# Splitting each level of a bidirectional gated scan by direction: seven two-sided levels become fourteen one-sided ones

### What does this kernel compute?

```python
def step(S, inp):
    qb, kb, vb, lf = inp
    b = jnp.cumsum(lf, axis=-2)
    diff = b[..., :, None, :] - b[..., None, :, :]
    decay = jnp.where(causal, jnp.exp(jnp.where(causal, diff, 0.0)), 0.0)
    scores = jnp.einsum('bhtd,bhtsd,bhsd->bhts', qb, decay, kb)
    o = jnp.einsum('bhts,bhsv->bhtv', scores, vb) + jnp.einsum('bhtd,bhdv->bhtv', qb * jnp.exp(b), S)
    ...

def _hgrn_bidir(q, v, lf_f, k_f, lf_b, k_b, s_f, s_b):
    o_f, s_f = _hgrn_chunk_scan(q, k_f, v, lf_f, s_f)
    rev = lambda a: jnp.flip(a, axis=1)
    o_b, s_b = _hgrn_chunk_scan(rev(q), rev(k_b), rev(v), rev(lf_b), s_b)
    return o_f + rev(o_b), s_f, s_b
```

### Which lines change?

Each of the seven levels is split into one for the forward and one for the backward direction. A half level's buffer holds 1024 columns instead of 2048: keys in one half of each block, queries in the other. The same buffer is the matmul's stationary side, whole, and its moving side, of which only the 64 query columns of each chunk are read. There are four buffers instead of two, VectorE copies one level later, and one fill step follows each half level instead of two each level. The masks grow from 8 to 15. The buffer of the diagonal's summed keys becomes the first of the four.

```diff
@@ -105,7 +105,7 @@
 
         NF = 52700
         A = ctx.enter_context(nc.sbuf_tensor("arena", [128, NF], F32))
-        LM = ctx.enter_context(nc.sbuf_tensor("lmask", [128, 8 * 128], U8))
+        LM = ctx.enter_context(nc.sbuf_tensor("lmask", [128, 15 * 128], U8))
         PS = ctx.enter_context(nc.psum_tensor("ps", [128, 8, 512], F32))
         stages = []
 
@@ -273,7 +273,7 @@
         top[0] = U0 + 7232
         LAT = take(2176)
         take(1024)
-        LMF = A[:, U0 + 4160:U0 + 5184]
+        LMF = A[:, U0 + 4160:U0 + 6080]
         s_x = [sem(f"s_x{i}") for i in range(4)]
         s_par, s_cst, s_lat, s_lm = [sem(n) for n in ("s_par", "s_cst", "s_lat", "s_lm")]
         n1 = stage("norm1")
@@ -1455,8 +1455,7 @@
         top[0] = Z
         PTf = take(1024)
         QFB = [take(1024) for _ in range(2)]
-        WL = [(A[:, o:o + 2048], A[:, o:o + 1024], A[:, o + 1024:o + 2048]) for o in (top[0], Z + 1024)]
-        take(2048)
+        WL = [take(1024) for _ in range(2)] + QFB
         STx = take(64)
         STf = A[:, TFo + 3072:TFo + 7168]
         O3 = TF.rearrange("p (i n) -> p i n", i=4)
@@ -1654,7 +1653,7 @@
                     else:
                         n -= 1
 
-        LEVELS = (64, 32, 16, 8, 4, 2, 1)
+        LEVELS = [(dr, w) for dr in range(2) for w in (64, 32, 16, 8, 4, 2, 1)]
         ALLSTEPS = 10 ** 6
 
         def sides(ap, w):
@@ -1713,26 +1712,28 @@
             t.wait_ge(*st.V.at("st", 1, 1, 3))
             for hp in range(2):
                 def blend(lv):
-                    _, K, T = WL[lv % 2]
+                    dr, w = LEVELS[lv]
+                    W = sides(WL[lv % 4], w)[:, :, 1 - dr, :]
                     t.wait_ge(*st.V.at("wk", hp, lv))
                     for h in range(2):
                         b = bank(t, (0, 1, 2, 3, 4, 5), st.V, "set", hp, lv, h)
                         for c in range(4):
                             o = 512 * h + 128 * c
-                            x = t.matmul(PS[:, b, 128 * c:128 * c + 128], K[:, o:o + 128], T[:, o:o + 128], start=True, stop=True)
+                            x = t.matmul(PS[:, b, 64 * c:64 * c + 64].rearrange("p (n t) -> p n t", t=w), WL[lv % 4][:, o:o + 128],
+                                         sides(WL[lv % 4][:, o:o + 128], w)[:, :, 1 - dr, :], start=True, stop=True)
                         x.then_inc(*st.P.step("bl", hp, lv, h))
-                for lv in range(7):
+                for lv in range(14):
                     if lv:
                         blend(lv - 1)
-                    fill(2)
-                blend(6)
+                    fill(1)
+                blend(13)
                 t.wait_ge(*st.V.at("dsum", hp))
                 q2 = Q[:, 1024 * hp:1024 * hp + 1024]
                 for h in range(2):
                     b = bank(t, (0, 1, 2, 3, 4, 5), st.V, "dg", hp, h)
                     for c in range(4):
                         o = 512 * h + 128 * c
-                        x = t.matmul(PS[:, b, 128 * c:128 * c + 128], QFB[0][:, o:o + 128], q2[:, o:o + 128], start=True, stop=True)
+                        x = t.matmul(PS[:, b, 128 * c:128 * c + 128], WL[0][:, o:o + 128], q2[:, o:o + 128], start=True, stop=True)
                     x.then_inc(*st.P.step("dg", hp, h))
                 t.wait_ge(*st.V.at("dg", hp, 1))
                 t.wait_ge(*st.V.at("qf", hp))
@@ -1808,11 +1809,10 @@
                         a.activation(KDT[h % 2][:, 0:n], PS[:, held(st.A, "kt", part, dr, h), 0:n], ACT.Copy
                                      ).then_inc(*st.A.step("kt", part, dr, h))
             for hp in range(2):
-                for lv in range(7):
-                    both = WL[lv % 2][0]
+                for lv in range(14):
                     a.wait_ge(*st.V.at("wd", hp, lv))
-                    a.activation(both, both, ACT.Exp).then_inc(*st.A.step("we", hp, lv))
-                    fill(2)
+                    a.activation(WL[lv % 4], WL[lv % 4], ACT.Exp).then_inc(*st.A.step("we", hp, lv))
+                    fill(1)
                 a.wait_ge(*st.P.at("dg", hp, 1))
                 for j, B in enumerate((BF, BB)):
                     a.activation(QFB[j], B[:, 1024 * hp:1024 * hp + 1024], ACT.Exp).then_inc(*st.A.step("qf", hp))
@@ -1911,39 +1911,38 @@
                 st.V.own(v).memset(PTf, 0.0).then_inc(*st.V.step())
 
                 def weigh(lv):
-                    _, K, T = WL[lv % 2]
-                    Kw = sides(K, LEVELS[lv])
+                    dr, w = LEVELS[lv]
+                    Wb, Kb, Qb = sides(WL[lv % 4], w), sides(kd2[dr], w), sides(q2, w)
                     v.wait_ge(*st.A.at("we", hp, lv))
-                    for dr in range(2):
-                        v.tensor_tensor(Kw[:, :, dr, :], Kw[:, :, dr, :], sides(kd2[dr], LEVELS[lv])[:, :, dr, :], ALU.mult
-                                        ).then_inc(*st.V.step())
-                    v.tensor_tensor(T, T, q2, ALU.mult).then_inc(*st.V.step("wk", hp, lv))
+                    v.tensor_tensor(Wb[:, :, dr, :], Wb[:, :, dr, :], Kb[:, :, dr, :], ALU.mult).then_inc(*st.V.step())
+                    v.tensor_tensor(Wb[:, :, 1 - dr, :], Wb[:, :, 1 - dr, :], Qb[:, :, 1 - dr, :], ALU.mult).then_inc(*st.V.step("wk", hp, lv))
 
                 def settle(lv):
-                    m = LM[:, 128 * lv:128 * lv + 128].unsqueeze(1).broadcast_to([128, 4, 128])
+                    dr, w = LEVELS[lv]
+                    m = sides(LM[:, 128 * lv:128 * lv + 128], w)[:, :, 1 - dr, :].unsqueeze(1).broadcast_to([128, 4, 64 // w, w])
                     for h in range(2):
+                        o4 = P3[:, h, :, :].rearrange("p c (n s t) -> p c n s t", s=2, t=w)[:, :, :, 1 - dr, :]
+                        d4 = PS[:, held(st.V, "set", hp, lv, h), 0:256].rearrange("p (c n t) -> p c n t", c=4, t=w)
                         v.wait_ge(*st.P.at("bl", hp, lv, h))
-                        st.V.own(v).copy_predicated(P3[:, h, :, :], m, c3(PS[:, held(st.V, "set", hp, lv, h), :])
-                                                    ).then_inc(*st.V.step("set", hp, lv, h))
-                for lv, w in enumerate(LEVELS):
-                    Kw, Tw = [sides(x, w) for x in WL[lv % 2][1:]]
+                        st.V.own(v).copy_predicated(o4, m, d4).then_inc(*st.V.step("set", hp, lv, h))
+                for lv, (dr, w) in enumerate(LEVELS):
+                    Wb, Bb = sides(WL[lv % 4], w), sides(b2[dr], w)
                     nb = 1024 // (2 * w)
-                    if lv > 1:
-                        v.wait_ge(*st.P.at("bl", hp, lv - 2, 1))
-                    for dr in range(2):
-                        Bb = sides(b2[dr], w)
-                        ref = (Bb[:, :, 0, w - 1:w] if dr == 0 else Bb[:, :, 1, 0:1]).broadcast_to([128, nb, w])
-                        v.tensor_tensor(Kw[:, :, dr, :], ref, Bb[:, :, dr, :], ALU.subtract).then_inc(*st.V.step())
-                        v.tensor_tensor(Tw[:, :, 1 - dr, :], Bb[:, :, 1 - dr, :], ref, ALU.subtract).then_inc(*st.V.step("wd", hp, lv))
+                    ref = (Bb[:, :, 0, w - 1:w] if dr == 0 else Bb[:, :, 1, 0:1]).broadcast_to([128, nb, w])
+                    if lv > 3:
+                        v.wait_ge(*st.P.at("bl", hp, lv - 4, 1))
+                    v.tensor_tensor(Wb[:, :, dr, :], ref, Bb[:, :, dr, :], ALU.subtract).then_inc(*st.V.step())
+                    v.tensor_tensor(Wb[:, :, 1 - dr, :], Bb[:, :, 1 - dr, :], ref, ALU.subtract).then_inc(*st.V.step("wd", hp, lv))
                     if lv:
                         weigh(lv - 1)
-                    if lv > 1:
-                        settle(lv - 2)
-                weigh(6)
-                settle(5)
-                v.tensor_tensor(QFB[0], kd2[0], kd2[1], ALU.add).then_inc(*st.V.step("dsum", hp))
-                settle(6)
-                m = LM[:, 128 * 7:128 * 8].unsqueeze(1).broadcast_to([128, 4, 128])
+                    if lv > 2:
+                        settle(lv - 3)
+                weigh(13)
+                settle(11)
+                settle(12)
+                v.tensor_tensor(WL[0], kd2[0], kd2[1], ALU.add).then_inc(*st.V.step("dsum", hp))
+                settle(13)
+                m = LM[:, 128 * 14:128 * 15].unsqueeze(1).broadcast_to([128, 4, 128])
                 for h in range(2):
                     v.wait_ge(*st.P.at("dg", hp, h))
                     st.V.own(v).copy_predicated(P3[:, h, :, :], m, c3(PS[:, held(st.V, "dg", hp, h), :])).then_inc(*st.V.step("dg", hp, h))
@@ -3006,12 +3005,13 @@
     put("sin2", np.sin(a2))
     put("one", np.ones((128, 128), f))
     s, t = p[:, None], p[None, :]
-    m = np.zeros((8, 128, 128), f)
+    m = np.zeros((15, 128, 128), f)
     for i, w in enumerate((64, 32, 16, 8, 4, 2, 1)):
         blk = s // (2 * w) == t // (2 * w)
-        m[i] = blk & ((s % (2 * w) < w) != (t % (2 * w) < w))
-    m[7] = s == t
-    return c, np.ascontiguousarray(m.transpose(1, 0, 2).reshape(128, 8 * 128))
+        m[i] = blk & (s % (2 * w) < w) & (t % (2 * w) >= w)
```

(3 more changed lines are left out.)

### What does the profiler show before the change?

How to read it: one execution, slowest core, us unless ns; L and a number is a source line. 1 busy time by engine, 2 the same in 40 slices (tenths; PEclk the granted TensorE clock), 3 DMA queues, 4 the chain that set the end, 5 groups by cost and what they waited for, 6 DMA issues and landing times.

```text
span 4135.5 us, 32035 instructions
## 1 busy us (share of the span) xinstructions
PE 3448.0 (83%) x10366; PEld 1725.6 (42%) x10366; DVE 2123.8 (51%) x4564; ACT 905.2 (22%) x1862; POOL 1404.6 (34%) x1337
## 2 busy tenths in 40 slices
PE   8468998999998889979899975569787777787787
PEld 4344544444454454545544564224332323322322
DVE  0567424422004366756525338965687887444443
ACT  1224412010014123632211223011221222111111
POOL 0214410000000004700001013443677777777775
PEclk9667999999999999979999988789999899999999
DMA  3010021434221121211212256766899999999997
GB/s 143 21 51 1 1 102 51 163 125 160 95 89 41 66 87 69 93 62 61 92 61 82 106 188 216 262 238 206 329 385 372 335 381 389 367 409 408 368 409 313
DMA packets 171908, 764.63 MB, mean 185 GB/s; under 512 B 19256, under 2 KB 19256, under 8 KB 160224
## 3 DMA queue, kind: packets, MB, share of 16 engines
q0 software_dynamic: 157904, 580.06, 37.3%
q1 hardware_dynamic: 13824, 182.51, 12.0%
q10 hardware_dynamic: 16, 0.02, 0.0%
HBM read 743.62 MB, written 18.89 MB: 184 GB/s over the span
## 4 chain that ended last, share of the span: by engine, by line
PE 48%; DVE 15%; POOL 9%; DMA 8%; issue 6%; ACT 3%; POOLq 0%; DVEq 0%; ACTq 0%
PE ps L252 14%; PE ps L258 12%; POOL arena L2753 9%; DMA arena<-in_pu,arena 6%; PE ps L1416 5%; PE ps L1346 5%; DVE arena L2783 5%; PE ps L2706 3%; PE ps L220 2%; DMA arena<-in_pv,arena 2%; PE ps L1722 1%; PE ps L1710 1%; PE ps L786 1%; PE ps L1031 1%; PE ps L2331 1%
## 5 line engine op out<-in xcount | busy, mean ns | idle before, releaser
L2706 PE MATMUL ps<-arena 128*128 128x512 f32 x2048 | 1000.5, 629 | 324.4 <-DMA arena<-in_pv,arena 161.5
L2783 DVE CUSTOM_DVE_ANT_0 arena<-arena 128x1024 f32<-128x1024 f32 x512 | 623.4, 1221 | 378.0 <-DMA arena<-in_pu,arena 376.7
L252 PE MATMUL ps<-arena 128*128 128x512 f32 (+1 forms) x1768 | 758.4, 589 | 31.9 <-ACT arena L2272 24.4
L2706 PEld LDWEIGHTS ps<-arena 128*128 128x128 f32 x2048 | 377.6, 197 | 928.1 <-issue 512.2
L2753 POOL DMA_INDIRECT arena<-in_pu,arena x512 | 542.1, 1059 | 378.6 <-issue 81.9
L2753 POOL DMA_INDIRECT arena<-in_pv,arena x512 | 538.5, 1052 | 194.6 <-issue 108.8
L258 PE MATMUL ps<-arena 128*128 128x512 f32 (+2 forms) x1408 | 531.8, 538 | 3.3 <-DVE arena L1144 0.9
L252 PEld LDWEIGHTS ps<-arena 128*128 128x128 f32 x1768 | 338.7, 193 | 437.4 <-issue 432.1
L258 PEld LDWEIGHTS ps<-arena 128*128 128x128 f32 x1408 | 268.5, 191 | 262.8 <-issue 218.3
L220 PE MATMUL ps<-arena 128*128 128x128 f32 x1046 | 193.2, 320 | 202.7 <-ACT arena L812 49.1
L2722 ACT ACTIVATE arena<-arena 128x128 f32<-128x128 f32 x512 | 191.5, 396 | 562.4 <-PE ps L2706 516.3
(11 more groups left out here) (342 smaller groups left out, 3253.9 us busy)
## 6 DMA issues: line engine op xcount, KB each, us to landing
arena<-in_w_in SPq DMA_DIRECT2D x27, 2048.0 KB, 8.8
arena<-in_w_ada SPq DMA_DIRECT2D x12, 2048.0 KB, 8.3
arena<-in_w_ff_in SPq DMA_DIRECT2D x8, 2048.0 KB, 12.8
arena<-in_w_ff_out SPq DMA_DIRECT2D x8, 2048.0 KB, 12.8
arena<-in_w_pq SPq DMA_DIRECT2D x8, 2048.0 KB, 9.3
aside<-arena POOLq DMA_DIRECT2D x20, 512.0 KB, 5.1
arena<-in_w_at SPq DMA_DIRECT2D x4, 2048.0 KB, 8.4
arena<-in_w_o SPq DMA_DIRECT2D x4, 2048.0 KB, 8.7
```

Of the source, the lines that this page charges most:

```text
L252: x = t.matmul(PS[:, b, 0:n], hT[:, k, i * 128:(i + 1) * 128], w[:, k, :], start=k == 0, stop=k == nk - 1)
L2706: x = t.matmul(PS[:, b + c, :], DG[n % 4], row(f)[:, 512 * c:512 * c + 512], start=j == 0, stop=j == 127)
L2783: v.tensor_tensor_reduce(row(f), row(f), TT[i], 1.0, 0.0, ALU.mult, ALU.add, DOT[i % 2][:, j:j + 1]).then_inc(*pe.V.step("dot", 128 * i + j))
```

### How fast was the old version?

| | |
|---|---|
| median of 3 runs | 4138.45 us (4137.33 to 4154.68) |
| the profiled execution | 4137.33 us |
| its span | 4135.5 us |
| TensorE matmul, busy | 3448.0 us (83%) |
| TensorE weight load, busy | 1725.6 us (42%) |
| VectorE, busy | 2123.8 us (51%) |
| ScalarE, busy | 905.2 us (22%) |
| GpSimd, busy | 1404.6 us (34%) |
| granted TensorE clock, mean | 0.93 |

### What did the forecast say?

TensorE was taken to set the pace where the change acts. Doubled blend matmuls +42.7 us, shorter drains and pair ends -8 us, larger mask about 0: sum +35 us, forecast 4173 us, range 4150 to 4186.

### Did it help?

The kernel now needs 1.1% more time.

| | before | after |
|---|---|---|
| median of 5 runs each | 4142.63 us (4137.33 to 4154.68) | 4190.44 us (4182.25 to 4193.11) |
| ratio | | 1.0114, 95% interval 1.0095 to 1.0134 |

What follows compares the result with a forecast made beforehand.

Steps and rivals of the forecast that it cites:

- TensorE decides: First head pair of a group: TensorE sets the pace, busy 60.65 of 61.80 us, VectorE 44.79.
- a blend costs its weight loads: Blend matmuls: columns are hidden behind the loads, so 64 cost what 128 do, 1.78 us more per level TensorE bounds.
- the 2-column matmuls: Sign from the trace before: 15 weight loads for matmuls of 2 columns took 1.75 us, as long as for 128 columns.
- 42.7 us: Levels covered by fill work in two groups: 24 levels x 1.78 us of added blend time, all on the path.
- the 8 us given back: Ends of head pairs in both groups: shorter drain and pair ends were to return 8 us in all.
- half levels with four buffers shorten the end of a pair: Estimated savings: 3 us in each second pair's drain, where fill has run out, and 1 us at each first pair's end.
- VectorE's work was taken as unchanged: Scan levels: VectorE's elements stay about equal, only in halves; no size was given for any added time.
- the larger mask: Mask loaded and converted early, beside the projections: cost about 0.

### Why was the prediction wrong in size and right in direction?

The prediction was 4173 us (4150 to 4186), a chance of 0.82 for slower; the kernel took 4190.44 us. The slowdown was forecast at 35 us and measured at about 48. Of the 17.4 us between the two totals 4.2 are the starting point: the forecast counted from 4138.45 us, the median of three runs of the kernel before, and five runs gave 4142.63.

**Right: TensorE decides while other work (the fill) runs between the blends, and a blend costs its weight loads.** A blend is the matmuls of one level of the scan's scores, and the change makes two half levels, one for each direction, out of each level. The forecast took the 2-column matmuls elsewhere in the kernel, whose loads were as dense as those of 128 columns, as a sign that halving the columns saves nothing. After the change 15 loads still take 1.75 us, 16 matmul instructions of 64 columns 1.73 us on the chain where 16 of 128 columns took 1.78, and a level went from 8.65 to 10.44 us. The kernel before, 4145.23 us beside these runs, took 4189.37 us with each blend matmul issued twice at full columns, as much as the change. With half of the blend's matmuls left out, the changed kernel took 4152.82 us. With all of them kept and only the stationary side cut from 128 to 64 columns it took 4165.82 us, and a blend 1.07 us instead of 1.73. So the main cause of the outcome is the doubled number of blend matmuls, each of which pays for a full 128-column load. The forecast put this at 42.7 us; measured were 12.8 and 12.4 us in the first head pairs of the two groups and 8.8 us twice in the filled parts of the second pairs, 42.8 in all.

The Trainium skill, on the page "TensorE: Matmul & The Clock Gate", section "LDWEIGHTS (loading the stationary operand)", has the load's time go by the number of weight columns; by its formula 128 columns are an estimated 107 ns and 64 columns 53 ns. The trace agrees in the spacing of the loads, at a granted clock of 0.99 to 1.00: 15 loads that overlap in 1.75 us are some 111 ns from one to the next, and with 64 weight columns 16 loads in 1.01 us are some 58 ns apart. It differs in the single load, recorded with a median of 192 and 137 ns, and at the lower clock, where the blend's instructions come every 222 ns in the drain; there the measurement decides.

**Wrong: the 8 us given back.** The other work that fills TensorE's time between blends runs out before the last levels of a group's second head pair; the time from there to the end of VectorE's last products is called the drain here. The step that failed is that half levels with four buffers shorten the end of a pair: 3 us for each second pair, 1 us for each first. No row stood behind these two estimates, and VectorE's work was taken as unchanged because its elements are. The drains, 19.9 us before, became 4.8 and 5.1 us longer, and the first pairs gained nothing (12.8 and 12.4 us more, against 7 x 1.78 = 12.5 for their blends alone). Where 8 us were to be given back, 10 were added: a swing of 18 us in the profile, more than the 13 us by which the slowdown was missed. The levels grew by 52.7 us in the profile and the medians by 48; the scan started 3.4 us earlier in that profile, and the rest of the difference stays open. Two things lie behind the longer drains:

- The masked copies do not halve. A copy of 512 elements took 0.730 us before; one of 256 takes 0.455 to 0.733 us, by level. In the view of one line, before and after (duration in ns, min/median/max):

```profile
L1926 DVE COPY_PREDICATED arena<-lmask,ps x56: 725/730/736, 1435.6 to 2004.0; 128x512 f32<-128x512 uint8 x56
```
```profile
L1927 DVE COPY_PREDICATED arena<-lmask,ps x112: 455/583/733, 1430.6 to 2052.8; 128x256 f32<-128x256 uint8 x112
```

With a block half of 64 tokens two of them take 1.02 us; with 4 tokens or fewer 1.56, as long as two full ones. The short runs come last in each direction, so at the end of a pair a half level's copies cost what a whole level's did. Timeline after, with runs of 64 and then at the end of the drain:

```profile
1430.56 1.02 DVE L1927 COPY_PREDICATED arena<-lmask,ps 128x256 f32<-128x256 uint8 x2
...
1570.12 3.21 DVE L1927 COPY_PREDICATED arena<-lmask,ps 128x256 f32<-128x256 uint8 x4
1573.13 1.25 DVE L1943 TENSOR_TENSOR arena<-arena 128x1024 f32<-128x1024 f32 x1
```

And because VectorE copies one half level later, five half levels of copies stand between the last fill step and VectorE's sum of the keys for the diagonal (L1944 before, L1943 after), about 6.6 us, where two whole levels, 3.1 us, stood before. That is the 3.5 us by which this sum came later: it ended 16.9 us behind the fill's end instead of 13.4. Had a copy of half the elements cost half of 0.730 us, the five would take an estimated 3.65 us, so most of the 3.5 us is the price of the short runs. Timeline before, the two levels of copies, the sum and the diagonal's matmuls:

```profile
1546.05 1.56 DVE L1926 COPY_PREDICATED arena<-lmask,ps 128x512 f32<-128x512 uint8 x2
...
1550.02 1.57 DVE L1926 COPY_PREDICATED arena<-lmask,ps 128x512 f32<-128x512 uint8 x2
1551.48 1.21 DVE L1944 TENSOR_TENSOR arena<-arena 128x1024 f32<-128x1024 f32 x1
...
1552.75 2.05 PE L1735 MATMUL ps<-arena 128*128 128x128 f32 x16 [0.35 <-DVE arena L1944]
```

- TensorE loses its clock in the drain, and for longer than before. It waits between blends for VectorE, the granted clock of the drain fell from 0.79 to 0.69, and three blends took 10.66 us where 5.2 were paid in the filled part. The diagonal's matmuls, which wait for VectorE's sum, took 3.19 us instead of 2.06. Lines from the chain after:

```profile
1564.01 10.66 PE ps L1722 x48
1574.66 3.19 PE ps L1736 x16
```

With useless matmuls put into TensorE's waits, the clock stayed at 0.99 and the drain came to 23.7 us instead of 24.8 (23.7 instead of 25.0 in the second group), so the clock is worth at least 1.1 us of it. All of this lies behind VectorE's sum, which ended 16.9 us behind the fill's end there too; what follows the sum took 6.8 us instead of 7.9 (6.5 before). So the three slow blends held up little, and the price of the clock is mainly the diagonal's matmuls. The Trainium skill's page "TensorE: Matmul & The Clock Gate", section "Part 1: The HAM clock gate", tells of a clock gate with two levels, half and full. These drains agree: with waits the granted clock is 0.69 and 0.63, and the three late blends, 48 instructions in 10.66 us or 222 ns each, run at the lower level (1.2 GHz; the granted clock of that stretch is 0.50), twice the 111 ns of the filled part; without waits it is 0.99.

So in the changed kernel the 4.8 us of the first drain are some 3.5 us up to the sum, which VectorE's copies account for, and some 1.4 us behind it, mostly the clock. Taking out the blend work does not win the 3.5 us back: with half of the blend's matmuls left out of the changed kernel the sum still ended 16.9 us behind the fill, and the drain took 25.2 us. Shorter copies alone may not have done it either: in the kernel before with each blend matmul issued twice, and VectorE's copies as before, the drain took 25.0 us and the sum ended 17.1 us behind the fill, held by TensorE at 161 ns an instruction instead of 111 (granted clock 0.71 in those blends). How the copies' short runs and their later place share the 3.5 us is read from the trace; no run changed the copies alone.

**Close to nothing: the larger mask.** Forecast at about 0. The scan did not start later than before: 3.4 us earlier in the profiled execution, which is left unexplained, and between 1.1 us earlier and 0.1 us later in the three altered versions of the changed kernel, which have the same mask. The 50.4 us by which the first gather is later is near the 48 us between the medians.

### What carries over to other kernels?

Before splitting a matmul in two with half the moving columns, in a stage where TensorE decides, find the price of its weight load from a narrow matmul in the same trace: where the load is the longer of the two, the halves cost twice the whole, and it is the stationary side that has to shrink. When a stage has other work that fills it up, look apart at the drain behind that work: there another engine may decide, and TensorE may run at the lower clock. Halving an instruction halves its time only if its fixed part and its run lengths stay out of the way, so take the price from the shape, not from the element count.

### What did the runs show of the hardware?

- A masked copy (copy_predicated, PSUM to SBUF, float32 under an 8-bit mask) of 256 elements took 0.455 us at the shortest, in runs of 64 elements, and 0.73 us in runs of 4 or fewer, the same as one of 512 contiguous elements.
- Matmuls of 64 stationary columns between ones of 128 left a gap: the first of their loads waited 0.76 us instead of 0.24, and a half level took 4.71 us where 4.33 were measured with half as many 128-column matmuls, whose loads take about as long in sum.
- Useless matmuls, 1.7 us of them in each wait, held the granted clock at 0.99 in a stretch where it had been 0.69 without them.
